# Recurrence, output projection, router and experts joined in one program, and one identity product per inverse in place of five

### Which function is being tuned?

```python
def wkv7_scan(r, w, k, v, a, b, reverse):
    def step(S, inp):
        r_t, w_t, k_t, v_t, a_t, b_t = inp
        sa = jnp.einsum('bhvk,bhk->bhv', S, a_t)
        S = S * w_t[:, :, None, :] + sa[..., None] * b_t[:, :, None, :] + v_t[..., None] * k_t[:, :, None, :]
        return S, jnp.einsum('bhvk,bhk->bhv', S, r_t)
    ...
def rwkv7_bidirectional(z, ...):
    ...
    wkv = wkv_f + wkv_b
    mean = jnp.mean(wkv, axis=-1, keepdims=True)
    var = jnp.mean(jnp.square(wkv - mean), axis=-1, keepdims=True)
    y = ((wkv - mean) * lax.rsqrt(var + LNX_EPS)).reshape(bsz, seq, RWKV_WIDTH) * lnx_g + lnx_b
    y = y + (bonus_f + bonus_b).reshape(bsz, seq, RWKV_WIDTH)
    return y * g
...
    x = x + g1 * (jnp.concatenate([att, rec], axis=-1) @ w_out)
    h = rms_norm(x, norm2_g) * (1 + sc2) + sh2
    x = x + g2 * hmoe(h, router_g_w, router_g_b, router_e_w, router_e_b, exp_w1, exp_w3, exp_w2)
```

### What was edited?

The second and third program become one. w_out is loaded in rows of 128 into memory that is free during the recurrence; norm and gate rows come before its end. In the last two steps (n = STEPS-1 and STEPS) the first four recurrence tiles are transposed and one and a half tiles of the output projection are computed; the last state update is left out. In `product`, the identity is multiplied only at l = 1; later factors go on adding to what stands in the bank. Slot 0 of the experts is filled wholly before the projection ends.

```diff
@@ sp_phase4
+                if n == 1:
+                    for k in range(4):
+                        sp.dma_start(wout[k], A["w_out"][0, k * P:(k + 1) * P, :]).then_inc(sem("wout_in"), 16)
+                if n == NSAMPLE + 2:
+                    for k in range(4, 6):
...
-            sp.wait_ge(sem("y_ready"), STEPS)
+            for name in ("mid_mm", "atok_ready", "rtok_ready"):
+                sp.wait_ge(sem(name), STEPS)
+            sp.wait_ge(sem("tr_mm"), 4 * STEPS)
             sp.dma_start(n2_row, A["norm2_g"][0].partition_broadcast(P)).then_inc(sem("mods_in"), 16)
...
-            sp.dma_start(wout, A["w_out"][0].rearrange("(k p) n -> p k n", p=P)).then_inc(sem("wout_in"), 16)
-            sp.wait_ge(sem("wout_in"), 16)
-            sp.wait_ge(sem("mods_in"), 16 * 7)
+            for t in range(NT_S):
+                sp.wait_ge(sem(f"rec_tok{t}"), 1)
+            for k in range(6, 8):
...
@@ pool_phase4
-            finished(nc.gpsimd, pool, own, whole(STEPS - 2))
-            with_bonus(nc.gpsimd, whole(STEPS - 1)).then_inc(sem("v_bonus"), 1)
-
             for g in range(2):
                 pool.wait_ge(sem("scale_plus1"), g + 1)
...
+            pool.wait_ge(sem("y_mm"), STEPS)
+            with_bonus(nc.gpsimd, whole(STEPS - 1)).then_inc(sem("v_bonus"), 1)
+            finished(nc.gpsimd, pool, own, whole(STEPS - 2))
@@ pe_phase4, product
-                for half in HALF2:
-                    mm(bank[7][half], eye16[half], was[half].rearrange("p g j c -> p (g j c)"), True)
+                if l == 1:
+                    for half in HALF2:
+                        mm(bank[7][half], eye16[half], was[half].rearrange("p g j c -> p (g j c)"), True)
@@ pe_phase4, the loop (the parts placed in it)
+                if n == STEPS:
+                    out_part(pe, 0, 0, 4, 8)
...
+                if n == STEPS - 1:
+                    rec_turned(pe, 0)
...
+                if n == STEPS - 1:
+                    rec_turned(pe, 1)
+                if n == STEPS:
+                    out_part(pe, 0, 1, 4, 8)
...
+                if n == STEPS - 1:
+                    rec_turned(pe, 2)
+                if n == STEPS:
+                    out_part(pe, 1, 0, 0, 4)
...
+                if n == STEPS - 1:
+                    rec_turned(pe, 3)
+                if n == STEPS:
+                    out_part(pe, 1, 0, 4, 8)
...
-                if m >= 0:
+                if 0 <= m < STEPS - 1:
                     advance(m)
+                if n == STEPS - 1:
+                    out_part(pe, 0, 0, 0, 4)
...
+                if n == STEPS - 1:
+                    out_part(pe, 0, 1, 0, 4)
...
+        def rec_turned(pe, i):
+            pe.wait_ge(sem(f"rec_tok{tile_of(i)}"), 1)
+            if i == 0:
+                pe.wait_ge(sem("L_ready"), 4 * STEPS)
+            elif i == NT_S:
+                pe.wait_ge(sem("y_ready"), STEPS)
+            elif i >= 2:
+                pe.wait_ge(sem("rec_evac"), i if i > NT_S else i - 1)
+            for j in range(NPAIR):
+                ins = nc.tensor.transpose(rec_bank(i)[:, j * P:(j + 1) * P], gate[:, tile_of(i), j * P:(j + 1) * P], ident)
+            ins.then_inc(sem("rec_tr"), 1)
...
+        def out_part(pe, t, hf, k0, k1):
...
+            if k1 == KD:
+                pe.wait_ge(sem("wout_in"), 128)
+                pe.wait_ge(sem("rec_evac"), NT_S if t < NT_S else NT)
+            for k in range(k0, k1):
+                ins = nc.tensor.matmul(out_bank(t, hf), catT[:, k, t * P:(t + 1) * P], wout[k][:, hf * 512:hf * 512 + 512],
+                                       start=(k == 0), stop=(k == KD - 1))
...
@@ sp_phase5
+            for n in range(3):
+                weights(n, 0)
+            for t in range(NT - 1):
+                h2_rows(t)
+
+            sp.wait_ge(sem("o5_mm"), 2 * NT)
+            weights(0, 1)
+            h2_rows(NT - 1)
+            weights(1, 1)
+            weights(2, 1)
+            weights(0, 2)
+            sp.wait_ge(sem("router_mm"), NT)
...
+            weights(1, 2)
...
             sp.wait_ge(sem("list_ready"), 1)
...
+            weights(2, 2)
@@ pe_phase5
+            for t in range(1, NT):
+                if t == 2:
+                    rec_turned(pe, NT - 2)
+                if t > 1:
+                    out_part(pe, t, 0, 0, KD)
+                if t == 2:
+                    rec_turned(pe, NT - 1)
+                out_part(pe, t, 1, 0, 3)
+                turned(t - 1)
+                out_part(pe, t, 1, 3, KD)
+                routed(t - 1)
```

More of the change, by code:

```diff
@@ L1071, in build @@
         eye16 = take(C // 2).bitcast(f16)
+        at_prep = top[0]
         sgw = [take(3 * W).rearrange("p (q c) -> p q c", q=3) for _ in range(2)]
@@ L1086, in build @@
         rhs16, res16 = rk_row[:, 0:W // 2].bitcast(f16), rk_row[:, W // 2:W].bitcast(f16)
-        nrm4 = take(NT * NH)
+        dead = at_rkv + NT * W
+        assert at_prep + 5 * D == at_prep + 6 * W + 4 * W and top[0] <= ARENA
+        nrm4 = arena[:, dead + 3000:dead + 3000 + NT * NH]
+        free_kkn, free_v = at_rkv + 3 * NT * W, at_rkv + 2 * NT * W
+        wout = [arena[:, a + j * D:a + (j + 1) * D] for a in (dead + W, P + 2 + 5 * TOK, free_kkn, free_v) for j in range(2)]
+        n2_row = arena[:, dead - W:dead + W]
+        at_sgw = at_prep
+        ss_row = arena[:, at_sgw:at_sgw + 4 * D].rearrange("p (g m d) -> p g m d", g=2, m=2)
+        g1_row = [arena[:, at_sgw + 4 * D:at_sgw + 5 * D], arena[:, free_kkn + 4 * W:free_kkn + 6 * W]]
         square4 = hT[:, 4, 0:W]
@@ L1093, in build @@
         N0 = 2 * NT_S
+        NSAMPLE = N0
         fresh = (0, N0)
@@ L1117, in sp_phase4 @@
                     sp.dma_start(sgw[n % 2][HALF2[s]], dir_dram[d, :, t, HALF2[s]].rearrange("q p c -> p q c")).then_inc(sem(f"sig_in{n % 2}"), 16)
-            sp.wait_ge(sem("y_ready"), STEPS)
+                if n == 1:
[3 more added lines that the diff above has]
+                    for k in range(4, 6):
+                        sp.dma_start(wout[k], A["w_out"][0, k * P:(k + 1) * P, :]).then_inc(sem("wout_in"), 16)
+            for name in ("mid_mm", "atok_ready", "rtok_ready"):
+                sp.wait_ge(sem(name), STEPS)
+            sp.wait_ge(sem("tr_mm"), 4 * STEPS)
             sp.dma_start(n2_row, A["norm2_g"][0].partition_broadcast(P)).then_inc(sem("mods_in"), 16)
             for g in range(2):
-                for to, m in ((ss_row[:, g, 1, :], 4), (ss_row[:, g, 0, :], 3), (g1_row[:, g, :], 2)):
+                for to, m in ((ss_row[:, g, 1, :], 4), (ss_row[:, g, 0, :], 3), (g1_row[g], 2)):
                     sp.dma_start(to, mod_dram[g, m * D:(m + 1) * D].partition_broadcast(P)).then_inc(sem("mods_in"), 16)
-            sp.dma_start(wout, A["w_out"][0].rearrange("(k p) n -> p k n", p=P)).then_inc(sem("wout_in"), 16)
-            sp.wait_ge(sem("wout_in"), 16)
-            sp.wait_ge(sem("mods_in"), 16 * 7)
+            for t in range(NT_S):
+                sp.wait_ge(sem(f"rec_tok{t}"), 1)
+            for k in range(6, 8):
+                sp.dma_start(wout[k], A["w_out"][0, k * P:(k + 1) * P, :]).then_inc(sem("wout_in"), 16)
         def pool_phase4(pool):
@@ L1309, in act_phase4 @@
                     square_out(n, 1)
+                if n == STEPS - 1:
+                    rec_out(act, 0)
                 if k < STEPS:
@@ L1319, in act_phase4 @@
                     u0_out(m)
+                if n == STEPS - 1:
+                    rec_out(act, 1)
                 if here:
@@ L1326, in act_phase4 @@
                     residual_out(m)
+                if n == STEPS - 1:
+                    rec_out(act, 2)
+                if n == STEPS:
+                    act.wait_ge(sem("mods_in"), 16 * 7)
+                    for g in range(2):
+                        nc.scalar.activation(ss_row[:, g, 1, :], ss_row[:, g, 1, :], ACT.Copy, bias=1.0).then_inc(sem("scale_plus1"), 1)
                 if whole(n - 2) is not None:
@@ L1334, in act_phase4 @@
                     x_out(n, 3)
+                    if n == STEPS - 1:
+                        rec_out(act, 3)
                     square_out(n, 5)
@@ L1347, in act_phase4, with rec_bank, rec_out @@
             root(whole(STEPS - 1))
[L1348 to L1359, removed]
+        def rec_bank(i):
+            return bank[i % 2] if i < NT_S else bank[3]
+        def rec_out(act, i):
+            t = tile_of(i)
+            act.wait_ge(sem("rec_tr"), i + 1)
+            src = rec_bank(i).rearrange("p (j s c) -> p j s c", j=NPAIR, s=2)
+            a, b = chunks_of(t)
+            nc.scalar.copy(catT[:, 4:8, chunk(a)], src[:, :, 0])
+            nc.scalar.copy(catT[:, 4:8, chunk(b)], src[:, :, 1]).then_inc(sem("rec_evac"), 1)
         def dve_phase4(dve):
@@ L1408, in advance_rest @@
             def advance_rest(m):
[L1410 to L1421, removed]
+                nxt = stp[(m + 1) % 2]
+                dve.wait_ge(sem("cme_ready"), m + 2)
+                if m + 1 in fresh:
```

(145 more changed lines are left out.)

7 lines of the change are left out of this document (2 added, 5 removed).

### What does the profiler show before the change?

The page is one execution under the profiler, slowest core; times in us unless marked ns, Lnnn a source line. Parts: engine busy times, 40 slices in busy tenths (PEclk is TensorE's granted clock), DMA queues, the critical chain, the costliest instruction groups (busy, mean ns, idle before and its releaser), DMA issues. The chain is left out here.

```text
span 1444.7 us, 29894 instructions
## 1 busy us (share of the span) xinstructions
PE 1169.4 (81%) x13181; PEld 727.0 (50%) x13181; DVE 413.1 (29%) x724; ACT 349.5 (24%) x730; POOL 277.2 (19%) x254
## 2 busy tenths in 40 slices
PE   5999999999985888888739983998887778877750
PEld 3555555555454777777724552554444444443430
DVE  2100144435653555544422324000000000000008
ACT  3200033443333545555421120111010010010004
POOL 0100012212343433446430000111111111111100
PEclk9999999999996999999979985999999998999995
DMA  9893313122323122120056129999999999999965
GB/s 323 300 327 140 115 40 110 52 81 91 114 88 76 47 47 47 26 47 3 4 219 257 44 75 379 376 399 387 405 404 394 403 408 403 401 403 396 408 256 220
DMA packets 77609, 314.73 MB, mean 218 GB/s; under 512 B 9392, under 2 KB 24072, under 8 KB 60734
## 3 DMA queue, kind: packets, MB, share of 16 engines
q1 hardware_dynamic: 71446, 298.94, 55.6%
q0 software_dynamic: 5120, 12.59, 2.5%
q10 hardware_dynamic: 936, 1.61, 0.3%
HBM read 291.56 MB, written 25.74 MB: 220 GB/s over the span
## 5 line engine op out<-in xcount | busy, mean ns | idle before, releaser
L2284 PE MATMUL bank<-arena 128*64 128x256 f32 x2048 | 254.6, 407 | 72.4 <-DMA arena<-in_exp_w 62.7
L896 PE MATMUL bank<-arena 128*128 128x512 f32 (+1 forms) x736 | 256.3, 496 | 4.1 <-DVE arena L487 2.0
L1502 PE MATMUL bank<-arena 64*64 64x64 f32 (+3 forms) x7344 | 212.5, 221 | 51.9 <-DMA arena<-direction_scratch 16.3
L2284 PEld LDWEIGHTS bank<-arena 128*64 128x64 f32 x2048 | 157.3, 146 | 179.4 <-DMA arena<-in_exp_w 73.8
L1502 PEld LDWEIGHTS bank<-arena 64*64 64x64 f32 (+2 forms) x7344 | 186.9, 126 | 79.0 <-issue 46.5
L896 PEld LDWEIGHTS bank<-arena 128*128 128x128 f32 x736 | 133.8, 189 | 99.2 <-issue 84.7
L2302 PE MATMUL bank<-arena 128*64 128x512 f32 x512 | 116.9, 598 | 16.7 <-ACT arena L2228 16.7
L2175 POOL DMA_INDIRECT arena<-h_scratch,arena x32 | 30.7, 960 | 413.4 <-PE bank L2271 270.0
L2250 DVE TENSOR_TENSOR arena<-bank,arena 128x256 f32<-128x256 f32 x32 | 13.6, 424 | 311.1 <-PE bank L2284 311.1
L2037 PE MATMUL bank<-arena 128*128 128x512 f32 x192 | 85.9, 602 | 9.4 <-PEq L2411 9.4
L2302 PEld LDWEIGHTS bank<-arena 128*64 128x64 f32 x512 | 34.2, 136 | 77.3 <-issue 54.6
(11 more groups left out here) (244 smaller groups left out, 1225.4 us busy)
## 6 DMA issues: line engine op xcount, KB each, us to landing
arena<-in_exp_w SPq DMA_DIRECT2D x96, 2048.0 KB, 44.7
arena<-in_ada_w SPq DMA_DIRECT2D x12, 2048.0 KB
arena<-in_w_in SPq DMA_DIRECT2D x11, 1024.0 KB, 8.2
direction_scratch<-arena SPq DMA_DIRECT2D x6, 1536.0 KB, 5.5
arena<-direction_scratch SPq DMA_DIRECT2D x24, 384.0 KB, 5.3
arena<-pick_out SPq DMA_DIRECT2D x6, 1024.0 KB, 10.5
arena<-in_x_sample SPq DMA_DIRECT2D x8, 512.0 KB, 5.5
arena<-mod_scratch SPq DMA_DIRECT2D x8, 512.0 KB, 9.5
```

Source lines behind the costliest of these rows:

```text
L896: return nc.tensor.matmul(bank[i % 3][:, 0:GR[p] * GW], w[:, k, :], hT[:, k, PART[p]], start=(k == 0), stop=(k == KD - 1))
L1502: return nc.tensor.matmul(out, lhsT, r, start=start, stop=True, skip_group_check=True)
L2284: ins = nc.tensor.matmul(bank[b + 2 * c.s][BLK * n:BLK * n + BLK, 0:HALF], xT[c.s][:, j, :], slot[c.w][:, j, n * HALF:(n + 1) * HALF], sta ...
```

### What were the times without the change?

| | |
|---|---|
| median of 3 (lowest, highest) | 1448.05 us (1447.07, 1451.2) |
| profiled execution, its span | 1446.65 us, 1444.7 us |
| TensorE busy / VectorE / ScalarE / GpSimd | 1169.4 / 413.1 / 349.5 / 277.2 us |
| recurrence | from about 455 us; its results are transposed (L1721) between 733.4 and 748.4 us |
| first product of the output projection | 758.22 us; last one ends at 853.81 us |
| expert weights, 96 transfers | in the page's chain 24% of the span |

### Faster or slower?

Change in run time: -1.2%.

| | before | changed |
|---|---|---|
| median of 4 | 1447.89 us (1447.07 to 1451.2) | 1429.71 us (1427.38 to 1435.29) |
| ratio, 95% interval | | 0.9876 (0.9841 to 0.9911) |
| profiled execution, span | 1446.65, 1444.7 us | 1435.29, 1433.5 us |

The change makes the kernel 18.2 us faster (12.9 to 23.0 by the interval), about half of the 35 us that were forecast. The profiled execution of the changed kernel is the longest of its four; 5.6 us of that lie ahead of the first solution, in a part that is nearly the same in both kernels and takes 488.0 to 493.9 us in the six traces.

A forecast was written before the change was run, and what follows sets the result against it. Recurrence and output projection were taken as bound by TensorE, the experts by weight transfers starting when routing ends; 1448 - 16 - 14 - 5 = 1413 us, within 1396 to 1428.

The forecast's parts named there:

- dropped identity products: Recurrence: four of five identity products go, 20.0 us of TensorE busy time, counted at 80%: 16 us less.
- joined program: Recurrence to output projection: projection work moves into the last two steps; projection ends at 840 against 853.8: 14 us less.
- first gather: Start of the experts: the gather took 9.12 us among queued weight loads, now spread and started earlier: 5 us less.
- the shorter products would only lengthen waits for copies: Recurrence, part of the way to a slower kernel: shorter identity products only lengthen waits for copies; no size of its own.
- The delay: Last two recurrence steps: projection parts and transposed tiles move in, so the recurrence ends 18 us later.
- The wait: After the last recurrence product: VectorE needs some 14 us, TensorE has 3 us of work ahead; stall near 12 us.
- The prediction's way to a slower kernel: Projection parts delay the recurrence by all their 25 us, the stall doubles, shorter products gain nothing: 1455 us; 3% slower.
- the deeper prefetch: Experts' weight slots: gives nothing itself, as in both kernels the slots are full when expert 0 frees the first.

### Why the prediction missed

The forecast was 1413 us, within 1396 to 1428; the measured median is 1429.71 us. The direction and what drives it were right: what brings the end of routing forward comes off the end. The sum had three terms, 16 us for the dropped identity products, 14 us for the joined program and 5 us for the first gather; they measured about 7, 6 and 5, together 18.

**Main cause of the outcome.** The joined program alone, with all five identity products kept, takes 12.9 us off (ratio 0.9911), the dropped identity products alone 7.3 us (0.995). In the joined program, the barrier and the loads between recurrence and projection are gone, and one and a half tiles of the projection are done in the last two steps of the recurrence: from the last recurrence product to the projection's end pass 91.8 us in place of 121.2. But 23.8 us of that are paid before, as the last two steps take 59.0 us in place of 35.2, so only 5.6 are left (9.0 in the trace of the joined program alone); the gather gives 5.0 more. TensorE was busy for nearly as long in both kernels, 126.8 and 127.9 us from step ten's solution to the projection's end, and its idle time fell from 29.5 us only to 22.9, since a new wait of 15.8 us stands where the gap between the programs was.

**Identity products: mis-sized.** The prediction took the 20.0 us of busy time of 48 pairs as their cost, counted 80% of it and came to 16 us. They were worth 7.3 us by time. One 64x512 f16 product is in flight for 403 ns, a 64x64 product of the same kind for 195 ns. Taking a pair out shortened a run of products by 0.17 to 0.22 us, against 0.417 us of busy time, and nine steps by 7.3 us for 36 pairs. So the busy time of a pair counts time in which the neighbouring instructions are under way as well. Over nine steps the group lost 15.6 us of busy time (19.1 to 3.5), all of TensorE's work together 6.2 us (178.2 to 172.0). The Trainium skill, "Perfetto Trace Analysis", Identifying the Most-Contended Engine, says that the busy share of matmuls is not a good measure of how close a kernel is to roofline, because pipelined instructions look smaller in the trace. As the price of a change it was no good measure here either, but these instructions looked larger: 0.417 us for a pair that cost 0.20. That the shorter products would only lengthen waits for copies did not come about: with the identity products dropped alone, TensorE's idle time over nine steps was 29.6 us, 31.2 before.

**Joined program: right mechanism, both halves too cheap.** The prediction counted 18 us of delay for the last recurrence product and a wait of 12 us for tile 0's h2. They were 23.8 and 15.8 us; 14 us of gain became 5.6.

- The delay. TensorE takes its work in the kernel's order, so what stands between a step's products holds up the step. The projection's one and a half tiles stand in the last two steps as six parts of four products each; they and the four transposed recurrence tiles take 23.2 + 2.4 = 25.6 us in the chain, where 24.7 were counted. Idle time and the dropped state update were to take in 7 us and took in 5.7 (25.6 + 3.9 - 23.8). The 3.9 us are what was missed: a gap of TensorE at 701 us in which it waits for nothing that the profile shows, where the longest such gap at that place before was 0.9 us. With the six parts put behind the last step instead, the last recurrence product came 18.3 us earlier, and still 5.5 us later than before. The gap is 2.8 us with five identity products and 3.4 us with the parts moved out, so it belongs to the joined program and not to the parts. From 696 to 712 us 3.7 MB of norm, gate and w_out rows move, and with them 0.05 MB of instructions. Whether the rows cause the gap, by holding up instructions or otherwise, was not tried and stays open.
- The wait. VectorE's chain from the last recurrence product to h2 was taken at 14 us and took 18.5. Of that, 3.2 us are GpSimd's doing: three operations of 0.69 us took 1.65 us beside GpSimd's, and a fourth 1.06. With GpSimd's work put earlier all four took 0.69 us and TensorE waited 12.6 us, near the 12 forecast. The remaining 1.3 us are the chain itself, which is 15.3 us long without GpSimd.

Where the parts stand is the larger matter, and the prediction named the wait without asking what could fill it. The same six parts behind the last step cover VectorE's finish: no wait, TensorE busy in 94.98 of 94.98 us, 1413.59 us in all (ratio 0.9757 to the kernel before). That this is near the forecast is chance: it is another kernel, and the identity products bring 7 us in it too, not 16.

The prediction's way to a slower kernel was priced at 1455 us. Its own terms give 1453: 733 + 25 + 77 + 24 = 859 us for the projection's end in place of 853.8, and nothing for the identity products and the gather. The delay came nearly whole, 23.8 of 25 us; the wait did not double.

**First gather: right.** 5 us were counted; it took 4.13 us in place of 9.12, with the transfer engines busy for 0.58 of that time in place of all of it, and everything behind the projection took 585.9 us in place of 590.9. From the gather's landing to the end pass 551.2 us, 551.1 before, so the deeper prefetch gave nothing else, as forecast. That the spread of the weight loads made the gather short agrees with this but was not tried alone.

### What carries over to other kernels?

Work that fills idle time on an in-order engine belongs where that engine waits longest on others, behind the instruction that starts their work, not in front of it: the same 21 us of products cost 15 us more inside the last two steps than behind them. Price a group of small pipelined matmuls by how much shorter a run of instructions gets without them. Where no such run exists yet, the mean flight time less that of their shortest neighbour was near it here (403 - 195 = 208 ns against 0.20 us); their own busy time was twice their cost. When two engines finish twin tiles side by side, look at whether their operations keep their length.

### What did the runs show of the hardware?

VectorE and GpSimd slow each other on elementwise float32 operations of 128x512 with both operands in SBUF: side by side, they took 1.64 and 1.59 us; alone, 0.69 and 1.27 us. They start in turns, and each engine starts its next one 1.67 us after its last. The Trainium skill, "SBUF — State Buffer", Who interferes with whom, says that a `tensor_tensor` with both inputs in SBUF contends with GpSimd's reads, as its second input comes through a read interface that the two engines share. The trace agrees that they contend; a pair of operations takes 1.67 us, somewhat less than the 0.69 + 1.27 = 1.96 us of one after the other.

Two identity products on opposite halves of the array, 512 columns each, cost TensorE together 0.17 and 0.22 us in two runs of products at a granted clock of 1.00 (2.4 GHz), and 0.20 us in the mean over 36 pairs.

After TensorE had stood for 15.8 us its granted clock was 0.50 (1.2 GHz), and eight instructions of a transposition took 1.97 us; where it had been busy without a break, at 1.00, the same took 0.87 us.
